# A decoder layer on one core: DMA issue order, one merge, one reduction and one loop rearranged

## The edit

Six things move. SyncE issues the `newS` loads and `load_k(1)` ahead of the `atok` loads and of `send_unit(NJ - 1, 2)`. The loads of the second gate go out behind batches 0 and 1, four at a time, and those of the first gate behind batches 2 to 5, two at a time; before, both went out behind batches 2 to 5. The load of `x1` goes out behind chunk 3 of the output projection instead of chunk 5. The merge of head pair 3 moves as a whole behind `weigh(1)` on VectorE and behind `rows_in(1)` on ScalarE. `eps_rows` and the nine products that it reads move from the end of the FFN to its start. On TensorE the units of the first three head pairs become a hardware loop with the same body.

```diff
--- before.py
+++ after.py
@@ -598,16 +598,16 @@
                     sp.dma_start(maskS[:, :], mk_scr.unsqueeze(0).to_broadcast([HEADS, DS, 1176])).then_inc(mS_in, 16)
                     load_v(0)
                     send_unit(NJ - 1, 1)
+                    sp.wait_ge(kvn_out, 16 * 2)
+                    for b in range(DB):
+                        sp.dma_start(newS[:, b, :], n_scr[DS * b:DS * b + DS, :, b, :].rearrange("q h n -> h q n")).then_inc(mS_in, 16)
+                    sp.wait_ge(k_fill, 8)
+                    sp.wait_ge(k2_done, 1)
+                    load_k(1)
                     sp.wait_ge(a_out, 16 * 2)
                     for j in range(2):
                         sp.dma_start(atok[:, :, j * P:(j + 1) * P], a_scr[j]).then_inc(at_in, 16)
-                    sp.wait_ge(kvn_out, 16 * 2)
-                    for b in range(DB):
-                        sp.dma_start(newS[:, b, :], n_scr[DS * b:DS * b + DS, :, b, :].rearrange("q h n -> h q n")).then_inc(mS_in, 16)
                     send_unit(NJ - 1, 2)
-                    sp.wait_ge(k_fill, 8)
-                    sp.wait_ge(k2_done, 1)
-                    load_k(1)
                     sp.wait_ge(kvn_out, 16 * 8)
                     load_new(0)
                     merge_load(NJ - 1)
@@ -638,10 +638,8 @@
                         load_new(b + 1)
                         if b == 2:
                             sp.wait_ge(mg, MG * NJ)
-                        if b >= 2:
-                            for k in range(2):
-                                for m in range(2 * b - 4, 2 * b - 2):
-                                    load_gate(k, m)
+                        for m in range(4 * b, 4 * b + 4) if b < 2 else range(2 * b - 4, 2 * b - 2):
+                            load_gate(1 if b < 2 else 0, m)
                     for n in range(2, KD // 2):
                         load_proj(n)
                     sp.wait_ge(k_fill, 8 * DB)
@@ -658,7 +656,7 @@
                     load_gates(2)
                     for m in range(KD):
                         load(C_OUT + m, wou[:, :, m * P:(m + 1) * P], KD, P, C_OUT + m)
-                        if m == 5:
+                        if m == 3:
                             sp.wait_ge(g_ready[2], U_PROJ + KD)
                             sp.dma_start(x1[:, :, :], xt_scr).then_inc(xt_in, 16)
                     continue
@@ -1276,11 +1274,11 @@
             act.wait_ge(kvn_out, 16 * 8)
             expo(0)
             for b in range(2):
-                if b == 1:
-                    merge_exp(3)
                 keys_in(b + 1)
                 probs_in(b)
                 rows_in(b)
+                if b == 1:
+                    merge_exp(3)
                 expo(b + 1)
             for i in range(NT):
                 act.wait_ge(mt_ready, i + 1)
@@ -1879,13 +1877,11 @@
             dve.wait_ge(mS_in, 16 * (DB + 1))
             softmax(0)
             for b in range(2):
-                if b == 1:
-                    merge_ops(3, 1, 8)
                 own_keys(b + 1)
                 probs_in(b)
                 weigh(b)
                 if b == 1:
-                    merge_ops(3, 9, 13)
+                    merge_ops(3, 1, 13)
                 softmax(b + 1)
                 out_in(b)
             for i in range(NT):
@@ -2061,6 +2057,7 @@
                         dve.tensor_tensor(cols(m2[:, m, :], c), cols(m2[:, m, :], c), gff(c, m + 1), ALU.add).then_inc(g_free[c], 1)
 
             hidden(0, 0, U_FF)
+            eps_rows()
             dve.wait_ge(facc_zero, 1)
             with dve.Fori(0, 5) as i:
                 hidden(i * 2 + 1, 1, i * 24 + (U_FF + 4))
@@ -2087,7 +2084,6 @@
                 dve.wait_ge(job_act, JOBS.index(("x", t)) + 1)
                 dve.tensor_tensor(yt[0:r, t, :], yt[0:r, t, :], yprod[t % 3][0:r, :], ALU.add).then_inc(yt_dve, 1)
 
-            eps_rows()
             after = {12: 0, 14: 1, 20: 2, 22: 3}
             for n, (c, m) in enumerate(LAST):
                 dve.wait_ge(g_ready[c], U_LAST + m + 1)
@@ -2453,7 +2449,7 @@
 
             for i in range(9):
                 qkv_part(0, 0, i)
-            for j in range(NJ - 1):
+            with pe.Fori(0, NJ - 1) as j:
                 unit(j, 0, (j, 1))
                 unit(j, 1, (j, 2))
                 unit(j, 2, (j + 1, 0))
@@ -2634,6 +2630,11 @@
             pe.wait_ge(w_split, C_FF + 5)
             for c in range(3):
                 up_part(3, c)
+            pe.wait_ge(rsF_ready, 3)
+            for t in range(NT + 1):
+                r = P if t < NT else NS
+                mm = pe.matmul(A[4][0:r, t:t + 1], rsF[:, t * P:t * P + r], ident[:, 0:1], start=True, stop=True)
+            mm.then_inc(fsum_ready, 1)
 
 
             def up(n, u, n0):
@@ -2667,8 +2668,6 @@
                 if k == 0:
                     for c in range(3):
                         pe.wait_ge(g_free[c], U_LAST)
-                if k == 1:
-                    pe.wait_ge(rsF_ready, 4)
                 if k >= 2:
                     if done[k - 2][0] == "f":
                         pe.wait_ge(fprod_done, done[k - 2][1] + 1)
@@ -2688,11 +2687,6 @@
                         mm = pe.transpose(banks[f // 4][0:r, (f % 4) * P:(f % 4 + 1) * P], src[:, f, t * P:t * P + r], ident[:, :])
                 mm.then_inc(job_ready, 1)
 
-            pe.wait_ge(rsF_ready, 3)
-            for t in range(NT + 1):
-                r = P if t < NT else NS
-                mm = pe.matmul(A[4][0:r, t:t + 1], rsF[:, t * P:t * P + r], ident[:, 0:1], start=True, stop=True)
-            mm.then_inc(fsum_ready, 1)
             pe.wait_ge(uL_ready, (FT // 2 - 1) * 2 + 4)
             pe.wait_ge(w_split, C_FF + 64 + 2)
             for n, (c, m) in enumerate(LAST):
```

## What the kernel has to compute

```python
# mixer, branch A: three head groups (window, dilation) = (128,1), (512,4), (2048,16), 8 heads of 64
def dilated_attn_sample(q, kv_all, past_rows, window, dil):
    idx = past_rows + jnp.arange(s_len)[:, None] - dil * jnp.arange(nk)[None, :]
    g = jnp.take(kv_all, jnp.maximum(idx, 0).reshape(-1), axis=1)...
    s = jnp.einsum('bshe,bskhe->bshk', q, g[:, :, :, 0]) * ATTN_SCALE
    p, lse = masked_softmax_stats(s, valid)
    return jnp.einsum('bshk,bskhe->bshe', p, g[:, :, :, 1]), lse
def merge_dilation_groups(outs, lses):
    w = jax.nn.softmax(jnp.stack(lses, axis=0), axis=0)
    return jnp.einsum('gblh,gblhe->blhe', w, jnp.stack(outs, axis=0))
# branch B: SSD scan. Then gates, output projection, residual, and a SwiGLU FFN:
x = x + rmsnorm(mixed @ w_out, post_mix_norm)
h = rmsnorm(x, pre_ffn_norm)
y = x + rmsnorm((silu(h @ w_up[:, :FF]) * (h @ w_up[:, FF:])) @ w_down, post_ffn_norm)
```

## Baseline

| what | value |
| --- | --- |
| time before, median of 3 runs | 3023.43 us (3022.86 to 3032.54) |
| profiled execution, its own time and its span | 3032.54 us, 3030.6 us |
| TensorE busy over the span | 2904.0 us (96%) |
| prompt attention, 1370 to 1520 us: TensorE busy, clock granted | 148.58 of 150 us, 1.00 |
| 1815 to 1845 us | 20.37 of 30 us, 0.67 |
| sample attention, 1845 to 1915 us | 47.61 of 70 us, 0.82 |
| sample attention, 1940 to 2013 us: the same, share of the DMA engines | 61.22 of 73 us, 0.91, 0.97 |
| end of sample attention, 2013 to 2045 us | 19.56 of 32 us, 0.76 |
| FFN, 2500 to 2960 us | 457.41 of 460 us, 1.00 |
| end, 2960 to 3030 us | 55.07 of 70 us, 0.88 |
| six stores of `send_unit(NJ - 1, 2)`, issue on SyncE | 1840.05 to 1848.13 us, 7.86 us |
| first eight merge steps of head pair 3 on VectorE (L1729 to L1752) | 1884.53 to 1887.41 us |
| products of L2694 (row sums of the FFN norm) | 2.05 us, from 2965.67 us |

### Its profile

One profiled execution on the slowest core, in us unless ns is written; L12 is line 12 of the kernel. 1 busy time (PEld: TensorE's weight loads), 2 busy tenths in 40 slices (PEclk: granted clock), 3 DMA queues, 4 the chain that ended last, 5 costly groups with the idle time before them and its releaser, 6 DMA issues.

```text
span 3030.6 us, 45822 instructions
## 1 busy us (share of the span) xinstructions
PE 2904.0 (96%) x17461; PEld 2688.8 (89%) x17461; DVE 1387.1 (46%) x2423; ACT 801.4 (26%) x1948; POOL 801.9 (26%) x546
## 2 busy tenths in 40 slices
PE   7999999999999999999999996779999999999997
PEld 6989998899899889899999983339999999999997
DVE  5465556545564654122232325668643333333334
ACT  4443144224313430232323332212420000000004
POOL 2333233322322232321211200024032232222322
PEclk9999999999999999999999997889999999999998
DMA  5535334334424352111313128795011111111111
GB/s 172 168 93 178 95 118 147 105 118 130 158 69 144 111 169 97 38 50 43 87 50 87 50 72 231 218 283 183 24 42 49 43 42 45 47 43 42 50 47 64
DMA packets 334133, 302.99 MB, mean 100 GB/s; under 512 B 26320, under 2 KB 302336, under 8 KB 332328
## 3 DMA queue, kind: packets, MB, share of 16 engines
q1 hardware_dynamic: 249464, 243.09, 26.4%
q10 hardware_dynamic: 84456, 56.93, 6.2%
HBM read 250.81 MB, written 102.91 MB: 117 GB/s over the span
## 4 chain that ended last, share of the span: by engine, by line
PE 89%; DVE 3%; DMA 2%; issue 2%; ACT 2%; POOL 1%; ACTq 1%; DVEq 0%; SPq 0%; POOLq 0%
PE ps L2127 24%; PE ps L2129 23%; PE ps L2128 23%; PE ps L2388 2%; PE ps L2272 2%; PE ps L2409 2%; PE ps L2493 1%; PE ps L2330 1%; PE ps L2327 1%; PE ps L2400 1%; PE ps L2279 1%; PE ps L2278 1%; PE ps L2534 1%; PE ps L2477 1%; DMA wraw<-in_w_out_dram 1%
## 5 line engine op out<-in xcount | busy, mean ns | idle before, releaser
L2127 PE MATMUL ps<-hH,wH 128*128 128x368 f32 (+1 forms) x2208 | 744.5, 337 | 7.4 <-POOL wL L761 2.2
L2129 PE MATMUL ps<-hH,wL 128*128 128x368 f32 (+1 forms) x2208 | 726.0, 329 | 0.0
L2128 PE MATMUL ps<-hL,wH 128*128 128x368 f32 (+1 forms) x2208 | 725.4, 329 | 0.0
L759 POOL CAST wH<-wraw 128x1024 fp32r<-128x1024 f32 (+1 forms) x178 | 199.3, 1120 | 1615.2 <-PE ps L2129 1286.6
L2127 PEld LDWEIGHTS ps<-hH,wH 128*128 128x128 f32 x2208 | 417.5, 189 | 45.5 <-issue 35.2
L761 POOL TENSOR_TENSOR wL<-wraw,wH 128x1024 fp32r<-128x1024 f32 (+1 forms) x178 | 439.6, 2469 | 14.3
L2128 PEld LDWEIGHTS ps<-hL,wH 128*128 128x128 f32 x2208 | 418.0, 189 | 0.5
L2129 PEld LDWEIGHTS ps<-hH,wL 128*128 128x128 f32 x2208 | 417.3, 189 | 0.0
L2127 PE MATMUL ps<-mH,wH 128*128 128x368 f32 (+1 forms) x1128 | 371.7, 329 | 3.2 <-issue 3.2
L2128 PE MATMUL ps<-mL,wH 128*128 128x368 f32 (+1 forms) x1128 | 370.2, 328 | 0.0
L2129 PE MATMUL ps<-mH,wL 128*128 128x368 f32 (+1 forms) x1128 | 370.0, 328 | 0.0
(11 more groups left out here) (394 smaller groups left out, 4627.2 us busy)
## 6 DMA issues: line engine op xcount, KB each, us to landing
wraw<-in_w_in_dram SPq DMA_DIRECT2D x92, 512.0 KB, 4.2
wraw<-in_w_up_dram SPq DMA_DIRECT2D x44, 512.0 KB, 3.8
ssdcr<-cum_scr ACTq DMA_DIRECT2D x32, 512.0 KB, 5.4
out_dram<-in_cache_kv_w_dram SPq DMA_DIRECT2D x16, 960.0 KB, 5.5
smkraw<-in_cache_kv_w_dram SPq DMA_DIRECT2D x45, 256.0 KB, 6.8
wraw<-in_w_down_dram SPq DMA_DIRECT2D x22, 512.0 KB, 3.6
smkraw<-in_cache_kv_w_dram SPq DMA_DIRECT2D x9, 1024.0 KB, 6.0
smvraw<-in_cache_kv_w_dram SPq DMA_DIRECT2D x35, 256.0 KB
```

The lines of the kernel that those rows point to most:

```text
L759: pool.tensor_copy(hi, a).then_inc(w_hi, 1)
L2127: pe.matmul(dst, hi, cols(mH[:, k, :], c), start=k == 0, stop=False)
L2128: pe.matmul(dst, hi, cols(mL[:, k, :], c), start=False, stop=False)
L2129: last = pe.matmul(dst, lo, cols(mH[:, k, :], c), start=False, stop=k == kt - 1)
```

## On the chip

The kernel now needs 0.7% more time.

The changed kernel takes 3047.79 us, the median of 6 runs (3044.62 to 3050.54), against 3027.18 us before (6 runs, 3021.5 to 3034.09). The ratio is 1.007, with a 95% interval of 1.0057 to 1.0084: some 20 us slower. The profiled execution has a span of 3055.9 us and took 3057.78 us, 10 us above the median, so its sums are a little too large; the one of the kernel before (3032.54 us) lies 5 us above its own.

The account below looks back on a forecast made before the run. The prediction took TensorE (96% busy) to bound the kernel. Its terms summed to -3 to +6 us, likeliest +1, which gave 3024 us, range 3013 to 3034; faster 0.17, same 0.69, slower 0.14.

Parts of the forecast that it names:

- the term for the loop: Loop over the attention units on TensorE, where it is 99% busy: 0 to 2 us of restarts.
- The nine small products: The nine small products (2.05 us) on TensorE move and don't vanish: under 1 us.
- The sample attention: TensorE's one thin stretch, with the moved loads, sends and merge: 0 to 4 us lost in sum.
- For batch 1 up to 2.4 us of gain: Sample attention, batch 1: TensorE starts the values at about 1869.8 instead of 1872.2 us, 2.4 us gained at most.
- The keys could not be issued earlier: Batch 1's key load, started at 1849.87 us, can hardly be issued earlier; it meets fewer bytes in flight, some 3 us.
- the 3 to 5 us put down for its keys: Sample attention, batch 2: its keys, queued later, come 3 to 5 us late.
- Moving the merge: Sample attention: moving the merge frees up to 3.4 us of the wait for the keys' copies.
- 2.9 were allowed: Sample attention: the merge's eight small steps, 2.9 us on VectorE, delay the merged rows by as much.
- The load of `x1`: Output projection: the earlier load may save the 2.0 us wait for `woX`.

## Afterwards

### Why the prediction was wrong

The prediction put the time at 3024 us, 1 us above the time before that was known then; the kernel took 3047.79 us against 3027.18, some 20 us more.

**The main cause** is how TensorE gets its instructions, above all at the two taken branches of the new loop over the attention units. In the trace of the changed kernel TensorE idles for 3.4 to 3.5 us at each, and the stretch around them takes 14.1 us more than before: 6.9 us of idle time, and most of the rest at half the granted clock behind it (0.50, the lower of its two levels, in a window where 17 matmuls ran instead of 30). With this loop alone in the kernel before, that stretch lost 11.3 us and the whole kernel 9 us (ratio 1.0027, 1.0015 to 1.004), as the FFN's loop gave 4.3 us back. With the loop turned so that 24 matmuls stand ahead of the branch, the loss shrank to 5.2 us there, the FFN gave back the same, and the whole lost nothing (0.9995, 0.9985 to 1.0004).

**The step that failed** is the term for the loop: "0 to 2 us of restarts", argued from TensorE being 99% busy in that stage, where the trace shows 14.1 us, and 11.3 with the loop alone. A busy share says nothing about a branch that isn't there yet. The trace before did hold the price: the branch of the FFN's loop took 3.4 to 3.7 us in it and cost only 0.6 to 1.0 us of waiting, because the matmuls that were already queued ran on for about 3 us. In the attention units the branch follows four small products behind a wait for VectorE, so nothing was queued. The Trainium skill, "Runtime: NRT & Kernel Launch", section "Instruction fetch mechanics", says that a taken branch whose target is outside the pages at hand makes execution wait for a fetch; the traces agree, with an instruction packet fetched during each of the new loop's two taken branches and 3.5 to 3.7 us of branch.

**A term that was missing** is the place of TensorE's program. The nine small products (row sums for the FFN's norm) were costed as work that moves, under 1 us. They also shift the FFN's loop by 36 instructions. With everything in the change but the attention loop the kernel took 3056.51 us (ratio 1.0095), 28 us over before. Its trace, of the fastest of its four runs, loses 17.7 us behind the four taken branches of the FFN's loop: after each, three matmuls, then a second wait of 2.0 to 2.2 us and half the clock. With 36 idle instructions put ahead of that loop in the kernel before and nothing else changed, the ratio was 1.0072; the same second waits were there (1.9 to 2.3 us), with half the clock behind two of the four, and the four branches lost 13.3 us, beside 5.8 us at the loop's entry, where the idle instructions themselves run. The full change doesn't have these second waits: there TensorE has four waits in the FFN for which the profile shows no cause but issue, 3.1 us in all, as before (3.2). It differs by the attention loop alone, which shortens the program ahead of the FFN and so, it seems, moves the body again. That's why the parts don't add up, and why taking the loop out of the change makes it no faster. With the attention loop alone the FFN even gained 4.3 us: its branch took 0.21 us, and no instruction packet was fetched in its second turn. Why the body stays at hand there and not in the kernel before was not settled.

**The sample attention** was forecast at 0 to 4 us lost, and in it TensorE's matmuls fell 2.7 us further behind the kernel before; but the size came out by luck, as not all of its steps held. The new order of loads, gates, `x1` and merge without any change on TensorE gave 1.0013 (0.9997 to 1.0029), about 6 us by the medians, with zero not excluded; the new order of batch 1's key load, the `atok` loads and the six stores alone gave 1.0017 (1.0006 to 1.0028). For batch 1 up to 2.4 us of gain were allowed. TensorE waited for its query for 8.5 us instead of 9.5, but with the old order of loads this wait was between 8.2 and 10.5 us from trace to trace, and with the new one between 8.1 and 9.5, so no gain is shown. The keys could not be issued earlier, as the prediction said. Batch 2's query was issued 22.0 us later than before, some 6 us more than the whole stage lagged by then (16.2 us) and more than the 3 to 5 us put down for its keys, and TensorE waited for it for 8.9 us. Moving the merge was to free up to 3.4 us of the wait for ScalarE's copies of the keys. That wait fell by 6.1 us (9.7 to 3.6), but with the order of loads changed alone and the merge where it was, it fell to 3.6 us too. What the merge's move does show is its cost: TensorE waits 4.1 us longer for the merged rows (7.6 instead of 3.5), where 2.9 were allowed. The gates and the merge had no run of their own.

**The load of `x1`** was taken for a possible gain of 2.0 us. It lost: standing ahead of chunk 4 of the output projection, it turned TensorE's wait of 2.0 us for `woX` into one of 3.5 us for `woR`. Before it could issue this load, SyncE's queue waited for TensorE:

```profile
SPq L661 <- PE ps L2125: 3.3, 1, 3.3
```

The weight chunks behind it in the queue had to wait as well, and TensorE's lag behind the kernel before grew from 21.4 to 24.4 us up to the end of the output projection. All three traces with this load moved have the 3.5 us for `woR`, and the five without have the 2.0 us for `woX`; it was never moved alone.

**The end of the kernel** was right in the sum: its waits are the same to 0.1 us (5.5 and 0.8 us), and the nine products took 3.6 us at their new place, with the half clock behind them, and gave back 2.7 us at the old one.

One reading was off without consequence: by the times given for it, TensorE was busy 0.61 to 0.84 of the sample attention, not 0.65 to 0.84.

### What to carry to other kernels

Price a hardware loop on TensorE by its branch: look up the branch's record in the loops of the same kernel (3.5 us here in the loops over the SSD and the FFN, 0.2 in the sample attention's; take the dearer one until a trace shows the other), subtract what the matmuls queued ahead of it cover, and add the half clock if the pause is long. Put the branch behind a long run of matmuls without waits, not behind a small product that waits for another engine. And when a stretch that nobody touched changes its time, look at the instruction packets and the waits for issue before looking for a cause in the work: adding or removing instructions ahead of a loop can cost more than the work they do.

### What the runs showed of the hardware

- A branch on TensorE took 76 to 83 ns where it was not taken, 0.2 us where no packet was fetched (the FFN with the attention loop alone or turned, and the sample attention's loop before), and 3.3 to 3.8 us where one was, with 4.2 to 4.6 us in the turned loop and 3.5 to 5.6 us in the loop over the SSD. The Trainium skill, "Advanced Engine Details and Errata", section "Control Flow Timing", puts a compare-and-branch at about 108 ns; the measurement decides, and what is dear is the branch with a fetch.
- With the attention loop alone the FFN's body, fetched in 7 packets during its first turn, then ran its second turn without a single one. The Trainium skill, "Runtime: NRT & Kernel Launch", section "Instruction fetch mechanics", gives TensorE 128 KiB of instruction memory, refilled in blocks of 16 KiB, and speaks of a window of two pages for a branch. Seven packets of 16 KiB fit the first; that none was fetched in the second turn does not fit the second, and the measurement decides.
- After such a branch a second wait of 1.9 to 2.3 us followed three matmuls later in two kernels; at the first branch of each it ended 1.4 and 1.6 us after a second instruction packet had moved. Whether it came depended on the place of the body: 36 instructions of padding brought it about.
- A pause of 3.2 to 3.5 us was followed by a granted clock of 0.50; behind pauses of 1.4 and 1.7 us in the turned loop it stayed at 1.00 once and fell once. Behind the nine one-column products, 2.05 us in which TensorE did not pause, it fell to 0.50 as well.
